# The last scaling of y: half of the columns written to the upper partitions, the left-over rows scaled by GpSimd

## What was changed

ScalarE's two instructions read rows 0 to 63 of y and write them to partitions 64 to 127 of `h1`, whose first 1024 columns are no longer read by then. Rows 64 to 66 of these columns stay where they are, and GpSimd scales them. The store of columns 0 to 1023 becomes three transfers: two of 62 rows from the upper partitions and one of 3 rows; VectorE's columns 1024 to 1535 get a transfer of their own from SyncE.

```diff
+Y_REST = slice(0, 1024)
+HIGH = P // 2
...
+        y_high = h1
...
+        def store_high(engine, cols):
+            engine.dma_start(t["y"][0:HIGH - O0, cols], y_high[HIGH + O0:P, cols]).then_inc(s.y_stored, 16)
...
             sp.wait_ge(s.y_made_act, 1)
-            store(sp, Y_FIRST)
+            store_high(sp, Y_FIRST)
             sp.wait_ge(s.y_made, 1)
             store(sp, chunk(N_OUT - 1))
+            sp.wait_ge(s.y_made, 2)
+            store(sp, Y_DVE)
+            sp.wait_ge(s.y_rest_made, 1)
+            sp.dma_start(t["y"][HIGH - O0:, Y_REST], y[HIGH:BLK, Y_REST]).then_inc(s.y_stored, 16)
             sp.wait_ge(s.stored, 3 * 16)
-            sp.wait_ge(s.y_stored, 3 * 16)
+            sp.wait_ge(s.y_stored, 5 * 16)
...
             for cols in (Y_FIRST, Y_ACT):
-                act.activation(y[:, cols], y[:, cols], ACT.Copy, scale=rstd[0:BLK, 5:6]).then_inc(s.y_made_act, 1)
+                act.activation(y_high[HIGH:P, cols], y[0:HIGH, cols], ACT.Copy, scale=rstd[0:HIGH, 5:6]
+                               ).then_inc(s.y_made_act, 1)
             act.wait_ge(s.y_made_act, 2)
-            act.wait_ge(s.y_made, 2)
-            store(act, slice(Y_ACT.start, Y_DVE.stop))
+            store_high(act, Y_ACT)
...
             pool.wait_ge(s.gf_in, 16)
+            pool.wait_ge(s.u_kept, 2)
+            pool.wait_ge(s.yg_made, N_OUT - 1)
+            pool.wait_ge(s.rstdf_made, 1)
+            pool.tensor_scalar(y[HIGH:BLK, Y_REST], y[HIGH:BLK, Y_REST], rstd[HIGH:BLK, 5:6], None, ALU.mult
+                               ).then_inc(s.y_rest_made, 1)
```

More of the change, by code:

```diff
@@ L256, in __init__ @@
         self.y_made_act = sem("y_made_act")
+        self.y_rest_made = sem("y_rest_made")
         self.dve_step = sem("dve_step")
```

## The program it belongs to

```python
def rms_norm(x, g):
    x32 = x.astype(jnp.float32)
    y = x32 * lax.rsqrt(jnp.mean(x32 * x32, axis=-1, keepdims=True) + RMS_EPS)
    return (y * g.astype(jnp.float32)).astype(x.dtype)
...
        hp = hp + merge_groups(bg, cy, ao, conv_norm_g[l], attn_norm_g[l], w_out[l])
        hp = hp + swiglu(rms_norm(hp, norm2_g[l]), w_gate[l], w_up[l], w_down[l])
...
    y_prompt = rms_norm(hp[:, N_META:], final_norm_g)
    y_sample = rms_norm(hs, final_norm_g)
```

## Where the time went without the edit

| what | value |
|---|---|
| time, median of 3 runs | 596.27 us (595.79 to 596.36) |
| the profiled execution, its own time | 596.2 us |
| its span, slowest core (core 5) | 594.6 us |
| spans of the 8 cores | 590.6 to 594.6 us |
| mean granted clock of TensorE, by core | 0.981 to 0.993 |
| busy share: TensorE, VectorE, ScalarE, GpSimd | 95%, 81%, 71%, 4% |
| chain that ended last: share of DMA | 96% |
| bytes read from and written to HBM | 195.09 MB, 0.95 MB |

### Profiler output for the unedited kernel

The page is one execution under the profiler, slowest core; times in us unless marked ns, Lnnn a source line. Parts: engine busy times, 40 slices in busy tenths (PEclk is TensorE's granted clock), DMA queues, the critical chain, the costliest instruction groups (busy, mean ns, idle before and its releaser), DMA issues.

```text
span 594.6 us, 8357 instructions; the slowest of 8 cores (590.6 to 594.6 us)
## 1 busy us (share of the span) xinstructions
PE 562.9 (95%) x2572; PEld 338.9 (57%) x2572; DVE 479.2 (81%) x431; ACT 420.6 (71%) x458; POOL 23.7 (4%) x27
## 2 busy tenths in 40 slices
PE   4899999999998999999899899989999999999995
PEld 2676665666555555665455555545555555554552
DVE  2768999879899788887777878678887868788895
ACT  3967769987868677775667666667766667677685
POOL 1000000607000000000000000000000000000000
PEclk9999999999999999999899999989999999999999
DMA  8999999999999999999999999999999999999994
GB/s 233 336 344 347 348 338 328 343 338 345 339 344 333 339 342 343 341 346 324 341 346 338 346 342 336 343 337 327 299 339 344 340 341 325 339 341 338 339 317 155
DMA packets 30040, 196.58 MB, mean 331 GB/s; under 512 B 3608, under 2 KB 3752, under 8 KB 6958
## 3 DMA queue, kind: packets, MB, share of 16 engines
q1 hardware_dynamic: 29312, 195.14, 96.7%
q10 hardware_dynamic: 654, 0.90, 0.6%
q0 software_dynamic: 32, 0.01, 0.0%
HBM read 195.09 MB, written 0.95 MB: 330 GB/s over the span
## 4 chain that ended last, share of the span: by engine, by line
DMA 96%; SPq 2%; PE 1%; issue 1%; ACT 0%; DVE 0%; ACTq 0%; DVEq 0%
DMA raw<-w_ff_in 46%; DMA raw<-w_down_in 23%; DMA raw<-w_in_in 18%; DMA raw<-w_out_in 8%; SPq L426 1%; SPq L424 0%; PE bank L465 0%; PE bank L456 0%; PE bank L457 0%; ACT x_blk L1021 0%; SPq L413 0%; SPq L428 0%; SPq L421 0%; ACT w_hi L753 0%; ACT rstd L1016 0%
## 5 line engine op out<-in xcount | busy, mean ns | idle before, releaser
L1043 DVE TENSOR_TENSOR w_lo<-raw,w_hi 128x2048 fp32r<-128x2048 f32 (+2 forms) x279 | 426.6, 1565 | 95.5 <-ACT w_hi L753 93.9
L753 ACT ACTIVATE w_hi<-raw 128x2048 fp32r<-128x2048 f32 (+2 forms) x280 | 362.1, 1324 | 147.3 <-PE bank L465 57.0
L456 PE MATMUL bank<-w_hi,hn_hi 128*67 128x512 f32 x352 | 141.7, 403 | 0.0
L457 PE MATMUL bank<-w_hi,hn_lo 128*67 128x512 f32 x352 | 140.7, 400 | 0.0
L465 PE MATMUL bank<-w_lo,hn_hi 128*67 128x512 f32 x352 | 97.6, 399 | 0.0
L456 PE MATMUL bank<-w_hi,f_hi 128*67 128x512 f32 x176 | 70.2, 399 | 1.4 <-ACT w_hi L753 1.3
L457 PE MATMUL bank<-w_hi,f_lo 128*67 128x512 f32 x176 | 69.2, 393 | 0.0
L465 PEld LDWEIGHTS bank<-w_lo,hn_hi 128*67 128x67 f32 x352 | 49.2, 140 | 34.0 <-issue 2.0
L456 PEld LDWEIGHTS bank<-w_hi,hn_hi 128*67 128x67 f32 x352 | 49.3, 140 | 33.6 <-issue 2.0
L457 PEld LDWEIGHTS bank<-w_hi,hn_lo 128*67 128x67 f32 x352 | 49.5, 140 | 32.8 <-issue 2.0
L456 PE MATMUL bank<-w_hi,x_hi 128*67 128x512 f32 (+1 forms) x160 | 65.0, 407 | 2.7 <-ACT w_hi L753 2.7
(11 more groups left out here) (164 smaller groups left out, 276.4 us busy)
## 6 DMA issues: line engine op xcount, KB each, us to landing
raw<-w_ff_in SPq DMA_DIRECT2D x88, 1024.0 KB, 12.2
raw<-w_down_in SPq DMA_DIRECT2D x40, 1024.0 KB, 9.3
raw<-w_in_in SPq DMA_DIRECT2D x35, 1024.0 KB, 12.7
raw<-w_out_in SPq DMA_DIRECT2D x16, 1024.0 KB, 12.4
raw<-w_down_in SPq DMA_DIRECT2D x16, 256.0 KB, 7.8
x_t<-x_t_in SPq DMA_DIRECT2D x1, 1170.0 KB, 12.1
raw<-w_in_in SPq DMA_DIRECT2D x2, 256.0 KB, 6.1
raw<-w_in_in ACTq DMA_DIRECT2D x2, 256.0 KB, 11.0
```

Source lines behind the costliest of these rows:

```text
L456: mm(out, a_hi[:, k0 + k, cols], w, start=first and k == 0, stop=False)
L457: mm(out, a_lo[:, k0 + k, cols], w, start=False, stop=False)
L753: act.activation(w_hi[:, n % SPLIT, cols], raw[:, n % RAW, cols], ACT.Copy).then_inc(s.hi_made, 1)
L1043: dve.tensor_tensor(w_lo[:, n % RAW, cols], raw[:, n % RAW, cols], w_hi[:, n % SPLIT, cols].bitcast(F32), ALU.subtract).then_inc(s.lo_made, 1)
```

## On the chip

The kernel now needs 0.98% more time.

The kernel became slower: 602.5 us (median) against 596.36 us for the kernel before beside it. The ratio is 1.0098, with a 95% interval of 1.0083 to 1.0114, that is 5.8 us (4.9 to 6.8), 596.36 times the ratio less one. The profiled execution took 603.03 us, the span of its slowest core, core 3, is 601.5 us.

A forecast was written before the change was run, and what follows sets the result against it. The prediction took weight loading to bound most of the run, and scaling and writing out y to set the end; the last byte at about 593.4 instead of 593.85 gave 596.27 - 0.4 = 595.9 us, range 595.2 to 596.9.

The forecast's parts named there:

- The place: Tail behind the last square: the change acts only there, on scaling y and writing it out; weight loading stays untouched.
- They keep their length: Scaling of y: ScalarE's two instructions (1.34 us) stay as long when written to other partitions, the free size still 512.
- GpSimd's instruction: Tail, scaling 3 rows of 1024 columns: twice the 1.27 us GpSimd took for 512 columns, from 589.7 to 592.2.
- the large transfers could end near 592.9 to 593.4: Writing out y: VectorE's columns issued at 591.2 to 591.6, bytes some 0.45 us later; before, bytes flowed until 593.85.
- The memory is read over more partitions: Writing out y: 62 rows of 1024 columns on upper partitions, one reason the 2.55 us of transfer could shorten.
- forecast gain of 0.4 us: End of the kernel: last byte at about 593.4 against 593.85 before, so 596.27 us becomes 595.9 us.
- Its path as a whole: Tail: GpSimd's scaling to 592.2, then issue 0.4, start 0.45, short packets 0.3 us; last byte about 593.4.
- The strongest way to the slower side: Tail: GpSimd held up by VectorE, scaling from 590.9 to 593.4, last byte 594.6, 0.75 us later: 597.0 us.
- The range and the chances: Whole kernel: 595.2 to 596.9 us; faster by over 0.2% 0.08, within 0.2% 0.86, slower by over 0.2% 0.06.

## Afterwards

### Why the prediction was wrong

The main cause of the measured outcome: each of the two stores from the upper partitions carries 62 rows, and 62 rows are spread over only 2 of the core's 16 transfer engines, where stores of 65 rows, as before, go over 13. The last bytes trickle out at 49 and then 25 GB/s, and the writing of y takes 8.75 us where it took 2.55 us. With 60 rows in place of 62 in these stores (two rows left unwritten), and nothing else changed, the loss was gone: 0.9994 of the time before, against 1.0098. With only the five stores of the change, all from the lower partitions, and all the old arithmetic the loss was whole, 1.0102.

- The place was right. The tail behind the last reciprocal is what changed: from the last reciprocal to the end 5.22 us became 10.47 us (means of the 8 cores), and the time rose by 5.8 us.
- That scaling keeps its length ("They keep their length") was right for ScalarE: two instructions take 1.33 us after, 1.34 us before. It was wrong for VectorE, whose scaling of 512 columns took 0.74 us beside GpSimd's instruction, against 0.47 us; nothing waited for the difference.
- The step that failed is "the large transfers could end near 592.9 to 593.4", the term for writing out y. It took the stores of 62 rows to run at the rate of the stores of 65 rows, and only asked how many bytes stand behind the last issue. Counted from the start of the reciprocal, which was at 589.42 on the slowest core before, this is 3.5 to 4.0 us; measured were 10.37 us (600.85 - 590.48) on the slowest core after. The prediction quoted the 78 packets for 65 rows and did not ask what the 13 extra ones were. With them read as one packet for each engine, and 62 = 2 x 31 beside 65 = 13 x 5, the sum would have been: 25 to 27 GB/s from one engine, the level of the GB/s row of before until 590.5; two stores of 124 KB on the same two engines are 124 KB for each, 4.7 to 5.1 us, and the shares of the two stores of 65 rows, 20 KB, add 0.8 us. That is 5.5 to 5.9 us for the bytes where 2.55 us were measured before, an end some 3 us later: the measured side, and about half of the measured size (8.75 us for the bytes). For the rest the trace shows where, not why: none of the store on ScalarE's queue had moved by 596.2 us, 3.6 us behind its issue.
- "The memory is read over more partitions" brought next to nothing that can be seen. With stores of 60 rows from the upper partitions and no scaling by GpSimd, the bytes took 2.4 us against 2.55 us, and the stretch from the last reciprocal to the end was 5.09 us against 5.22 us. The forecast gain of 0.4 us was mis-sized too; at most 0.13 us of it was there.
- GpSimd's instruction was sized nearly right. It was put at 2.5 us, and took 2.84 us for its 1024 columns from 0.36 us behind the start of the reciprocal. Its path as a whole was put too short: the last byte of the store behind it was to come 4.0 us behind the start of the reciprocal (593.4 - 589.42), and with the large stores cut to 60 rows it came at 4.6 us (595.8 - 591.18) on the slowest core, which is more than the forecast gain of 0.4 us. The strongest way to the slower side named in the prediction, GpSimd held up by VectorE, is not what happened. It was VectorE's instruction that grew. With GpSimd's instruction taken out of the change the ratio stayed at 1.0074, and with 60 rows that instruction made 0.08 us of the stretch from the reciprocal to the end.
- The range and the chances followed from taking the transfer rate as given: 6% for slower, with the one cause that could add several microseconds not in the list of rivals.

The chain of waits named GpSimd's queue as its last piece. GpSimd's arithmetic had been done for 7.8 us when the kernel ended (601.5 - 593.68); the wait of SyncE for y, 7.1 us, and the flat GB/s row showed what the kernel waited for.

### What to carry to other kernels

Before a store is cut along its rows, factor the new row count: 65, 62 and 60 rows ran on 13, 2 and 15 engines here. Read it back from the packets of the queue (where a row is one packet, as here, packets less rows is the number of engines) and from a flat GB/s row at 25 or 49. A transfer that ends the kernel has nothing behind it to hide in, so a row count with a poor divisor is dearest there: 5.8 us in this kernel. The stores of 60 rows show the cause and are no repair, as they leave two rows of y unwritten in half of the columns; a kernel that splits the rows well and writes them all was not run.

### What the runs showed of the hardware

- One transfer engine moved 25 GB/s in packets of 2 KB (the last 1.5 us of the changed kernel), two moved 49 GB/s (the 2 us before). That the level of 25 is one engine is read from the halving and from the 2 engines of the store. Two engines do not always keep 49 GB/s: with the same stores all from the lower partitions the last 6.3 us lay at 7 to 52 GB/s, mostly 22 to 37, though for a part of it only one engine may have been at work.
- The kernel before has such a stretch as well: after the weights, until 590.5, its GB/s row stands at 27, about the level of one engine. One store there, of keys and values, has 67 rows, a prime number. That this store is the cause was not tried. It ended ahead of y, whose bytes begin at 591.3, so no cost of it shows.
- GpSimd took 2.84 us for 3 rows of 1024 columns, 2.8 ns a column, where VectorE took 0.47 us for 67 rows of 512, 0.9 ns a column. The Trainium skill, in "GPSIMD Engine Reference", section "Engine selection", calls GpSimd roughly line-rate for one input; that does not hold for this instruction, three times slower than VectorE's by the column. It ran beside VectorE's work in every run, so its time alone is not shown.
- VectorE's same instruction took 0.47 to 0.48 us in each run without GpSimd's scaling and 0.74 us beside it. The Trainium skill, in "SBUF — State Buffer", section "SBUF: two separate sides", names the port that GpSimd and VectorE share as a place of contention, and the slowing agrees, though that the port is the cause was not tried. The same section of the Trainium skill also says that the engine that starts second is blocked until the first is done; that does not agree, as VectorE's instruction (591.48 to 592.22) began and ended within GpSimd's (590.84 to 593.68).
- The same five stores took longer from the lower partitions than from the upper ones, in two kernels without GpSimd's scaling: 11.68 against 10.42 us from the reciprocal to the end (means of the cores). Most of it stands on the even cores, 12.16 to 12.33 against 10.05 to 10.16 us; on the odd ones it is 10.96 to 11.36 against 10.71 to 10.80 us. With the lower partitions the issue of the fifth store took 2.00 to 2.41 us on the even cores and 0.29 to 0.33 us on the odd ones. Why is left open.
